# From block 2 on, the row of inverse roots is spread over the partitions by two transfers through device memory instead of a TensorE transpose and a ScalarE copy

### What does this kernel compute?

```python
h = rmsnorm(x, norm1_w)                      # x * rsqrt(mean(x*x) + 1e-6) * w
qa, ka, va, qb, fb, ib, gb = split(h @ w_in) # attention (a) and gated recurrence (b)
ya = sliding_window_attention(qa, ka, va)
fg = lb + (1 - lb) * sigmoid(fb)             # decay, by token and channel
kh, vh = 1 - fg, ib
b  = cumsum(log(fg))                         # along the tokens
yb = recurrence(qb, kh, vh, b)               # a state is carried over all earlier tokens
x  = x + concat(ya, yb) @ w_out
x  = x + (silu(gate) * up) @ w_down          # gate, up = rmsnorm(x, norm2_w) @ w_gate_up
```

### Which lines change?

For blocks 2 to 7 the step `rsT` is left out on TensorE and ScalarE. In its place SyncE, in the round before the one that uses the row and after the roots were computed, stores the block's 256 roots to a buffer in device memory, waits for the store to land, and loads the row back, repeated to all 128 partitions. VectorE waits for that load. Blocks 0 and 1 keep the old way.

```diff
+ROW_FROM = 2
...
         add(("proj", "F", r))
-        add(("rsT", r))
+        if r < ROW_FROM:
+            add(("rsT", r))
         if not last:
             add(("natload", r + 1), ("xload", r + 1))
...
         if not last:
-            add(("nat", r + 1))
+            add(("nat", r + 1), ("rsrow", r + 1))
...
+    rs_rows = nc.dram_tensor("rs_rows", (ROUNDS, TT, P), F32, kind="Internal").ap()
...
+            elif kind == "rsrow":
+
+                r = step[1]
+                sp.wait_ge(rs_ready, rs_at(r))
+                with nc.allow_non_contiguous_dma("one number of each token"):
+                    sp.dma_start(rs_rows[r].rearrange("t p -> p t"), rs[:, r, :]).then_inc(rs_row_stored, 16)
+                wait_proj_read(sp, "F" if r > 2 else "G", r - 2, 1)
+                sp.wait_ge(rs_row_stored, 16 * (r - ROW_FROM + 1))
+                sp.dma_start(rs_bc[r % 2][:], rs_rows[r:r + 1].rearrange("one t p -> one (t p)").broadcast_to([P, TB])).then_inc(rs_bc_loaded, 16)
...
                 if p == 0:
-                    wait_misc_read(dve, ("rsT", r))
+                    if r < ROW_FROM:
+                        wait_misc_read(dve, ("rsT", r))
+                    else:
+                        dve.wait_ge(rs_bc_loaded, 16 * (r - ROW_FROM + 1))
```

More of the change, by code:

```diff
@@ L494, in build_in @@
     first_x_loaded = [sem(f"first_x_loaded{part}") for part in range(len(FIRST_X))]
+    rs_row_stored, rs_bc_loaded = sem("rs_row_stored"), sem("rs_bc_loaded")
     xm_loaded, x_nat_loaded, x_nat_squared = sem("xm_loaded"), sem("x_nat_loaded"), sem("x_nat_squared")
```

### What did one profiled run look like?

One profiled execution on the slowest core, in us unless ns is written; L12 is line 12 of the kernel. 1 busy time (PEld: TensorE's weight loads), 2 busy tenths in 40 slices (PEclk: granted clock), 3 DMA queues, 4 the chain that ended last, 5 costly groups with the idle time before them and its releaser, 6 DMA issues.

```text
span 495.1 us, 7527 instructions; the slowest of 8 cores (494.3 to 495.1 us)
## 1 busy us (share of the span) xinstructions
PE 482.0 (97%) x2983; PEld 429.3 (87%) x2983; DVE 288.0 (58%) x464; ACT 274.9 (56%) x468; POOL 22.4 (5%) x41
## 2 busy tenths in 40 slices
PE   4899999999999999999999999999999999999997
PEld 4888999898998989899897888888888888888885
DVE  3586431596664467654566476676766466646613
ACT  4569532867383474759388553666564536454511
POOL 3100000000000004000000010000000000000000
PEclk9999999999999999999999999999999999999999
DMA  7993448131303022230006966537447744864002
GB/s 209 329 305 118 164 171 255 43 128 32 140 1 134 39 85 86 73 100 1 1 1 218 287 216 194 182 135 226 148 151 242 198 161 153 254 179 160 3 0 86
DMA packets 13524, 69.42 MB, mean 140 GB/s; under 512 B 1584, under 2 KB 2864, under 8 KB 6064
## 3 DMA queue, kind: packets, MB, share of 16 engines
q1 hardware_dynamic: 13488, 68.93, 43.5%
HBM read 67.88 MB, written 1.05 MB: 139 GB/s over the span
## 4 chain that ended last, share of the span: by engine, by line
PE 93%; SPq 2%; DMA 2%; DVE 2%; issue 0%; ACT 0%; DVEq 0%
PE pj L923 20%; PE pj L924 19%; PE pj L925 19%; PE misc L992 13%; PE misc L993 6%; PE st_bank L992 4%; PE st_bank L1037 3%; PE st_bank L993 2%; DMA w_raw<-w_first 2%; PE misc L1027 1%; SPq L577 1%; DVE sq_sums L1251 1%; PE misc L1176 1%; PE misc L1018 1%; PE misc L1115 1%; SPq L581 1%
## 5 line engine op out<-in xcount | busy, mean ns | idle before, releaser
L1228 DVE TENSOR_TENSOR w_lo<-w_raw,w_hi 128x2048 fp32r<-128x2048 f32 x44 | 99.8, 2291 | 50.8 <-ACT w_hi L702 50.7
L923 PE MATMUL pj<-x_hi,w_hi 128*128 128x256 f32 x320 | 93.1, 291 | 8.1 <-DVE w_lo L1242 8.1
L992 PE MATMUL misc<-h_lo_hi,w_hi 128*128 128x512 f32 (+1 forms) x272 | 95.3, 395 | 0.0
L924 PE MATMUL pj<-x_lo,w_hi 128*128 128x256 f32 x320 | 91.5, 286 | 0.0
L925 PE MATMUL pj<-x_hi,w_lo 128*128 128x256 f32 x320 | 91.5, 286 | 0.0
L702 ACT ACTIVATE w_hi<-w_raw 128x2048 fp32r<-128x2048 f32 x44 | 82.7, 1905 | 8.2 <-DMA w_raw<-w 7.9
L993 PE MATMUL misc<-h_lo_hi,w_lo 128*128 128x256 f32 (+1 forms) x272 | 75.4, 277 | 0.0
L923 PEld LDWEIGHTS pj<-x_hi,w_hi 128*128 128x128 f32 x320 | 62.5, 195 | 9.3 <-issue 7.7
L923 PE MATMUL pj<-w_hi,x_hi 128*128 128x512 f32 (+1 forms) x168 | 64.3, 382 | 1.1 <-DVE w_lo L1242 1.1
L925 PE MATMUL pj<-w_hi,x_lo 128*128 128x512 f32 (+1 forms) x168 | 63.0, 375 | 0.0
L924 PE MATMUL pj<-w_lo,x_hi 128*128 128x512 f32 (+1 forms) x168 | 62.9, 374 | 0.0
(11 more groups left out here) (198 smaller groups left out, 700.8 us busy)
## 6 DMA issues: line engine op xcount, KB each, us to landing
w_raw<-w SPq DMA_DIRECT2D x43, 1024.0 KB, 7.2
x_raw<-xT SPq DMA_DIRECT2D x7, 1024.0 KB, 6.0
x_sq<-x_nat SPq DMA_DIRECT2D x7, 1024.0 KB, 5.7
w_raw<-w_first SPq DMA_DIRECT2D x16, 256.0 KB, 9.7
w_raw<-kv_first SPq DMA_DIRECT2D x4, 256.0 KB, 7.4
x_mid<-x_nat SPq DMA_DIRECT2D x1, 1024.0 KB, 6.3
y<-x_mid SPq DMA_DIRECT2D x4, 256.0 KB, 2.5
x_raw<-x_first SPq DMA_DIRECT2D x3, 256.0 KB, 8.3
```

The lines of the kernel that those rows point to most:

```text
L923: pe.matmul(to, still[0], moving[0], start=start, stop=False, skip_group_check=True)
L924: pe.matmul(to, still[0], moving[1], start=False, stop=False, skip_group_check=True)
L992: pe.matmul(halves[:, :, rows], still_hi, h2_both[:, :, k, rows], start=start, stop=False, skip_group_check=True)
L1228: dve.tensor_tensor(w_lo[s][:], w_raw[s][:], w_hi[s][:].bitcast(F32), ALU.subtract).then_inc(w_ready, 1)
```

### What were the times without the change?

| | |
|---|---|
| Time, median of 3 runs | 498.39 us (497.75 to 514.89) |
| The profiled execution's own time | 496.97 us |
| Span of that profile, slowest core | 495.1 us (all cores 494.3 to 495.1) |
| TensorE busy | 482.0 us, 97% of the span |
| VectorE, ScalarE, GpSimd busy | 288.0, 274.9, 22.4 us |
| TensorE's share of the chain that ended last | 93% |
| DMA, mean over the span | 139 GB/s |

### What happened to the run time?

New time over old: 1.130, so slower.

The changed kernel takes 562.8 us (559.6 to 565.0), the kernel before 497.8 us (497.5 to 498.4): 1.130 times as long, with an interval of 1.125 to 1.136. The prediction was 495.6 us, between 493.6 and 498.0. The profiled execution took 562.19 us; its span is 560.4 us on the slowest core and 548.2 us on the fastest, so no core escapes.

The account below looks back on a forecast made before the run. The prediction took TensorE to bound the rounds over blocks 2 to 7. Six matmul pairs at 0.45 us (2.7 us) plus 0.1 us made 2.8 us, with the added transfers hidden: 498.4 - 2.8 = 495.6 us, between 493.6 and 498.0.

Parts of the forecast that it names:

- small stores land in about 2.5 us: On SyncE's queue in each round: small stores land in about 2.5 us, loads of 1 MB in 5.7 us.
- store and load back together at 5 to 8 us: Two added transfers a round on SyncE's queue should take 5 to 8 us, the row arriving long before it is wanted.
- wanted most of a round later, so this stays hidden: On SyncE's queue: the next block's loads leave 4 to 8 us later, but are wanted most of a round later.
- The way to the other side: Slow single-number store holds SyncE, VectorE gets the row late: 3 us in six rounds, about 513 us; slower by over 2%: 0.04.
- 21.5 us from the roots to the use of the row: For block 3, roots are done at 121.7 us and the row is wanted at 143.2 us, 21.5 us later.
- 2.7 us of matmuls: On TensorE's chain, blocks 2 to 7: six pairs of float32 matmuls taken off, 0.45 us each, save 2.7 us.
- 0.1 us for going into float32 and back: On TensorE, where a pair stands alone between projections, going into float32 and back may cost more: 0.1 us added, an estimate.

### Why was the prediction wrong?

**The main cause.** The store writes 256 single numbers of 4 bytes into one 1 KB of device memory, and that delays the transfers behind it. From the issue of the store to ScalarE's start on the block's x loaded behind it are 26.5 to 31.1 us in the changed kernel; with the same 256 numbers written 512 bytes apart, and the row that is read back written beside them in one piece, they are 12.4 to 17.1 us. A round takes 39.7 us by this instead of 27.5 us. With the store and the wait for it left out (the repeating load reading an old row) the kernel took 494.98 us where the kernel before took 496.99; with the store put back into that kernel, but its numbers 512 bytes apart, it took 494.81 us, and the store landed in 2.0 us. With the store into one 1 KB, and the repeating load replaced by one of 128 other rows, the kernel took 539.05 us.

**The step that failed: "small stores land in about 2.5 us".** The prediction priced the store of the roots by that, and store and load back together at 5 to 8 us. It took the figure from the stores of the output. Those are 256 KB each in long rows; this one is 1 KB in 256 pieces that lie next to each other. The size in bytes was the wrong thing to compare by. The real price was 6.9 to 17.3 us until the store counted as landed and, where it counted after 7 us, transfers that hardly moved for some ten more: on core 7, with the repeating load and x already issued, the trace shows 2 and 5 GB/s from 102 to 114 us.

The Trainium skill, "DMA: Bandwidth & Descriptors", section "Rules for kernel authors", says that an access whose last dimension isn't contiguous becomes one descriptor for each element, and its section "Specifications" that transfers of under 512 bytes are done by reading, modifying and writing. The trace agrees with the first: there are 3,312 packets of under 512 bytes in the changed kernel and 1,680 with the store left out, which makes 272 for each of the six stores, 256 and 16 more. The second alone wouldn't tell the outcome: 4-byte pieces 512 bytes apart landed in 2.0 us, and what they cost hung on their lying together.

**The second step that failed: the next block's loads leave later but are "wanted most of a round later, so this stays hidden".** TensorE does want the next block's x most of a round later, but ScalarE and VectorE make its high and low parts before they turn to the present block's decay, in the order of their steps. In the kernel before (SyncE's queue and ScalarE, core 7):

```profile
126.97 0.33 SPq L608 DMA_DIRECT2D x_raw<-xT  x1
```

```profile
137.76 3.31 ACT L735 ACTIVATE x_hi<-x_raw,consts 128x256 fp32r<-128x256 f32 x8
```

That x landed 5.9 us after its issue: under 5 us of slack, not most of a round. And the delay isn't paid once: the squares and roots of the next block come behind that x on ScalarE, the store behind the roots, and the next load of x behind the store. That closes a loop which sets the length of a round by itself: 7.6 us store, 21.7 us load, 3.3 us of ScalarE on x and about 7 us to the next store make about 40 us, against TensorE's 27.5. The six stores are 39.7 us apart on the slowest core, the roots were 27.5 us apart before: five times 12.2 us is 61 of the 65 us by which the span grew. In a hole on core 0 TensorE's granted clock falls to 0.50, its level of 1.2 GHz; TensorE is then busy for longer, but inside rounds whose length the loop sets (38.8 us on that core).

**The way to the other side was half seen.** As its strongest way to a slower kernel the prediction named a slow store of single numbers that holds SyncE, so that VectorE gets the row late, and priced it at 3 us a round, which came out as 12.2; the mechanism was also another in part. VectorE never waited for the row, since x came later still, though the row had become slow too: on core 0 the wait for the store of 16.5 us and the landing of the row after 6.2 us (median) make 22.7 us, where the prediction counted on 21.5 us from the roots to the use of the row. And SyncE's queue wasn't what held the loads: with SyncE's wait taken away and the repeating load on ScalarE's queue, x was issued as early as before, still landed 21.9 us later, and the kernel took 555.94 us. The Trainium skill's page "DMA: Bandwidth & Descriptors", section "Issuing engines are not separate DMA queues", says that transfers run on the same 16 engines whoever issues them. That run's trace fits: the repeating load on the other queue took 11.4 us there, against 5.5 us where the single numbers lay apart.

**What was right.** TensorE was the bound before, and the work taken off it is worth somewhat less than the rows said: 2.7 us of matmuls and 0.1 us for going into float32 and back were forecast; with the harm of the store removed, 2.0 us came out (494.98 against 496.99, one execution). No run shows the 0.1 us: in the chain of the kernel before, a pair that stands alone between projections (at 193.83 us) takes 0.45 us, as one with other small matmuls behind it does (at 251.77 us). Where the rest went is open.

**What stays open.** How the single writes hold each other up, in the transfer engines or in the memory, no run shows; nor why the store counted as landed after 7 us on some cores and after 16 on others, how far apart the numbers have to lie, or whether it matters that all eight cores store at nearly the same time. The store doesn't hold up all that follows: with 128 other rows loaded behind it, those rows landed in 2.4 us on core 5, and only the x behind them took 17.1 us. Loading the row just written to all partitions costs on top of the store (559.6 to 565.0 against 539.05 us where 128 other rows were loaded), though a row written in one piece and read back at once costs nothing that shows; that the reads wait for the single writes to the same 1 KB is argued from this, not shown.

### What carries over to other kernels?

Price a transfer by its pieces and where they land, not by its bytes: a turn of tokens from partitions to a row by a store of single numbers is a burst of tiny writes to one place, and here 1 KB of it cost more than a load of 1 MB (7 to 17 us against about 6). When a transfer is added, look at what else is on the way at the same time and which engine takes that up first in its own order, since slack seen from TensorE may not exist for the engine that prepares its data. And when rounds feed each other, follow the new wait once around: if it comes back to itself without the busiest engine in it, its length becomes the length of the round.

### What did the runs show of the hardware?

- 256 writes of 4 bytes into one 1 KB counted as landed after 6.9 to 17.3 us, with all eight cores storing at nearly the same time; the same writes 512 bytes apart took 1.6 to 2.4 us. From the issue of the store to ScalarE's start on the x loaded behind it were 26.5 to 31.1 us, with 128 writes of 8 bytes into one 1 KB 18.5 to 21.9 us, with the 4-byte writes 512 bytes apart 11.5 to 17.1 us.
- The recorded packets of such a store were over within 1 us while it took 16.1 us to land (core 4, with 128 other rows loaded behind it), so the DMA row of the profile looks idle and not full.
- A store that counts as landed isn't always over for the others: in the changed kernel, on core 7, loads of 1 MB issued some 7 us after the first store took 18.9 and 22.3 us instead of about 6.
